# A router by token, with the top two found by counting, in a one-core decoder trunk

**Profiler page.** One profiled execution on the slowest core, in us unless ns is written; L12 is line 12 of the kernel. 1 busy time (PEld: TensorE's weight loads), 2 busy tenths in 40 slices (PEclk: granted clock), 3 DMA queues, 4 the chain that ended last, 5 costly groups with the idle time before them and its releaser, 6 DMA issues.

```text
span 1626.3 us, 22500 instructions
## 1 busy us (share of the span) xinstructions
PE 1593.3 (98%) x8342; PEld 1347.3 (83%) x8342; DVE 1250.1 (77%) x976; ACT 1009.5 (62%) x899; POOL 111.5 (7%) x125
## 2 busy tenths in 40 slices
PE   9999999999999998999999999999999999999996
PEld 9899888888888987888888888888888888888884
DVE  6787567545447558987987987987987988988987
ACT  6645564343434554776776776766767767767763
POOL 2487000000000000300000000000000000000000
PEclk9999999999999999999999999999999999999998
DMA  8484147655545534999999999999999999999990
GB/s 292 156 282 133 53 159 245 223 175 194 195 179 190 174 129 153 373 394 386 381 378 343 383 383 334 383 387 338 383 384 332 389 381 332 387 386 329 388 389 26
DMA packets 204828, 467.61 MB, mean 288 GB/s; under 512 B 12016, under 2 KB 18416, under 8 KB 204784
## 3 DMA queue, kind: packets, MB, share of 16 engines
q1 hardware_dynamic: 201744, 460.60, 77.8%
q10 hardware_dynamic: 2336, 4.29, 0.8%
q0 software_dynamic: 704, 2.10, 0.3%
HBM read 457.51 MB, written 9.45 MB: 287 GB/s over the span
## 4 chain that ended last, share of the span: by engine, by line
PE 82%; DVE 9%; POOL 4%; issue 3%; ACT 1%; DMA 0%; DVEq 0%; SPq 0%; POOLq 0%; ACTq 0%
PE ps L1063 24%; PE ps L1065 24%; PE ps L1064 23%; DVE w_lo L1766 2%; PE ps L1488 2%; POOL X L530 2%; DVE w_lo_more L1766 2%; POOL ab L525 1%; PE ps L1097 1%; PE ps L1099 1%; PE ps L1100 1%; PE ps L1382 1%; DVE X L1812 1%; DVE X L1809 1%; DVE X L1793 1%
## 5 line engine op out<-in xcount | busy, mean ns | idle before, releaser
L1766 DVE TENSOR_TENSOR w_lo<-raw,w_hi 128x2048 fp32r<-128x2048 f32 x237 | 539.9, 2300 | 120.6 <-ACT w_hi L600 118.7
L600 ACT ACTIVATE w_hi<-raw 128x2048 fp32r<-128x2048 f32 x236 | 448.3, 1913 | 90.0 <-PE ps L1065 42.9
L1766 DVE TENSOR_TENSOR w_lo_more<-raw,w_hi_more 128x2048 fp32r<-128x2048 f32 x191 | 428.8, 2285 | 8.4 <-ACT w_hi_more L600 8.3
L600 ACT ACTIVATE w_hi_more<-raw 128x2048 fp32r<-128x2048 f32 x191 | 358.5, 1909 | 5.1 <-DMA raw<-in_moe_w_down 2.9
L888 ACT ACTIVATE hTh<-ps 128x512 fp32r<-128x512 f32 (+1 forms) x62 | 39.7, 640 | 297.5 <-PE ps L1488 297.5
L1063 PE MATMUL ps<-w_hi,xeh 128*128 128x512 f32 x480 | 187.6, 391 | 3.4 <-DVE xel L2232 2.0
L1065 PE MATMUL ps<-w_hi,xel 128*128 128x512 f32 x480 | 186.8, 389 | 0.0
L1064 PE MATMUL ps<-w_lo,xeh 128*128 128x512 f32 x480 | 186.8, 389 | 0.0
L1063 PE MATMUL ps<-w_hi_more,xeh 128*128 128x512 f32 x416 | 166.5, 400 | 0.0
L1065 PE MATMUL ps<-w_hi_more,xel 128*128 128x512 f32 x416 | 162.4, 390 | 0.0
L1064 PE MATMUL ps<-w_lo_more,xeh 128*128 128x512 f32 x416 | 162.2, 390 | 0.0
(11 more groups left out here) (349 smaller groups left out, 2768.0 us busy)
## 6 DMA issues: line engine op xcount, KB each, us to landing
raw<-in_moe_w_gate SPq DMA_DIRECT2D x112, 1024.0 KB, 7.9
raw<-in_moe_w_up SPq DMA_DIRECT2D x112, 1024.0 KB, 8.1
raw<-in_moe_w_down SPq DMA_DIRECT2D x112, 1024.0 KB, 7.2
raw<-in_gdn_w_in SPq DMA_DIRECT2D x23, 1024.0 KB, 5.9
raw<-in_ffn_w_gate SPq DMA_DIRECT2D x14, 1024.0 KB, 6.0
raw<-in_ffn_w_up SPq DMA_DIRECT2D x14, 1024.0 KB, 5.9
raw<-in_ffn_w_down SPq DMA_DIRECT2D x14, 1024.0 KB, 5.2
raw<-in_sb_w_in SPq DMA_DIRECT2D x12, 1024.0 KB, 5.4
```

Source lines behind the costliest of these rows:

```text
L600: nc.scalar.activation(unit_hi(j), raw_slot(j), ACT.Copy).then_inc(hi_done, 1)
L1766: V.tensor_tensor(unit_lo(j), raw_slot(j), unit_hi(j).bitcast(F32), ALU.subtract).then_inc(lo_done, 1)
```

**Old kernel.**

| what | value |
|---|---|
| median of 3 runs | 1632.53 us |
| the profiled execution's own time | 1628.11 us |
| its span in the profile | 1626.3 us |
| TensorE matmul (PE) busy | 1593.3 us, 98% of the span |
| VectorE (DVE) busy | 1250.1 us, 77% |
| ScalarE (ACT) busy | 1009.5 us, 62% |
| GpSimd (POOL) busy | 111.5 us, 7% |
| HBM read | 457.51 MB, 287 GB/s over the span |
| share of PE in the chain that ended last | 82% |

**Computes.**

```python
def swiglu(x, w_gate, w_up, w_down):
    return (jax.nn.silu(x @ w_gate) * (x @ w_up)) @ w_down

def moe_swiglu(x, router, w_gate, w_up, w_down):
    B, S, D = x.shape                      # 1, 256, 1024
    xt = x.reshape(-1, D)
    logits = (xt @ router).astype(jnp.float32)          # 256 x 8
    top_val, top_idx = lax.top_k(logits, TOP_K)         # TOP_K = 2
    gates = jax.nn.softmax(top_val, axis=-1)
    combine = jnp.sum(jax.nn.one_hot(top_idx, N_EXPERTS, dtype=jnp.float32) * gates[..., None], axis=1)
    combine = combine.astype(x.dtype)
    y = jnp.zeros_like(xt)
    for e in range(N_EXPERTS):                          # inner width 3584
        y = y + combine[:, e:e + 1] * swiglu(xt, w_gate[e], w_up[e], w_down[e])
    return y.reshape(B, S, D)
```

**Patch.**

- Logits: the token activations are now the stationary operand and the router weights (high and low side by side) the moving one, so the logits come out with tokens on the partitions, without a transpose. High and low sums are added as they are read.
- Choice: for each logit it is counted how many of the eight are greater, or equal with a lower index; a place under 2 is chosen. The two one-hot tables are made later from the places.
- Ranks: `mask`, `LT` and `ONES` are now fp32r.
- Rows of round 0: ScalarE copies the normalized rows to `Xh`, GpSimd subtracts to `Xl`, both fp32r; the gather multiplies each by `pick` (fp32r), into two sets of banks (4 to 7), so that `xeh` and `xel` are both plain copies. Clearing banks 4 to 7 moves into round 0.
- Order: slot arithmetic (`dispatch`) moves from ahead of the first chunk to behind the third, `gates` from behind the first to behind the fifth; ScalarE's Exp moves behind its fourth chunk. The load of `meta` is issued by GpSimd instead of SyncE.

```diff
@@ -547,6 +555,13 @@
                   .then_inc(zn_done, 1)
+            for n, (t, w) in enumerate(((0, slice(0, D)), (1, slice(0, 512)), (1, slice(512, D)))):
+                if n == 0:
+                    pool.wait_ge(ln_dve[2].sem, ln_dve[2].after("b11"))
+                pool.wait_ge(xh_done, n + 1)
+                nc.gpsimd.tensor_tensor(Xl[:, t, w], X[:, t, w], Xh[:, t, w].bitcast(F32), ALU.subtract).then_inc(xl_done, 1)
+
+
             pool.wait_ge(zeroed, 16 * (ROUNDS + 1))
...
@@ -560,6 +575,8 @@
...
                       .then_inc(meta_sent, 16)
+            pool.wait_ge(meta_sent, 16 * TOPK * NT)
+            nc.gpsimd.dma_start(meta[:], meta_by_slot.rearrange("(r p) c -> p r c", p=P)).then_inc(meta_in, 16)
             nc.gpsimd.iota(tokens[:], pattern=[[1, SEQ]], base=1, channel_multiplier=0,
...
@@ -606,6 +623,27 @@
...
                                          ACT.Copy).then_inc(xt_hi, 1)
+
+            def row_high(t, w):
+                nc.scalar.activation(Xh[:, t, w], X[:, t, w], ACT.Copy).then_inc(xh_done, 1)
+
+            def last_normalized(th, banks):
+
+                nc.scalar.activation(warm[:, 2], rw[:, 0, 0:1], ACT.Sqrt, scale=0.0)
+                for t in range(NT):
+                    act.wait_ge(ln_dve[2].sem, ln_dve[2].after(f"ag{t}"))
+                    nc.scalar.activation(sdev[:, t], mv[:, t, 1:2], ACT.Sqrt, bias=LN_EPS).then_inc(ln_act[2].sem, 1)
+                    for half in range(2):
+                        if t == 1:
+                            act.wait_ge(ln_dve[2].sem, ln_dve[2].after(f"b1{half}"))
+                            row_high(1, slice(512 * half, 512 * half + 512))
+                        act.wait_ge(xt_pe, 12 + 2 * t + half + 1)
+                        nc.scalar.activation(th[:, 4 * half:4 * half + 4, t * P:(t + 1) * P],
+                                             ps[:, banks[t] + half, :].rearrange("p (k s) -> p k s", s=P),
+                                             ACT.Copy).then_inc(xt_hi, 1)
+                    if t == 0:
+                        act.wait_ge(ln_dve[2].sem, ln_dve[2].after("b01"))
+                        row_high(0, slice(0, D))
             def layer_norm(k, th=None, banks=None):
@@ -988,12 +1026,20 @@
...
             hi(U_MOE)
-            layer_norm(2, xTh, (2, 6))
+            nc.scalar.activation(counting[:, 0, :], LT, ACT.Copy).then_inc(R_act.sem, 1)
+            nc.scalar.activation(counting[:, 1, :], ONES, ACT.Copy).then_inc(R_act.sem, 1)
+            last_normalized(xTh, (2, 6))
             act.wait_ge(ln_dve[2].sem, ln_dve[2].after("b11"))
             load_ln(3)
-            for k in range(1, 6):
+            for k in range(1, 4):
+                hi(U_MOE + k)
+            for half in range(2):
+                act.wait_ge(K_pe.sem, K_pe.after(f"x{half}"))
+                nc.scalar.activation(xeh[:, 4 * half:4 * half + 4, :].rearrange("p k s -> p (k s)"), ps[:, 4 + 2 * half, :],
+                                     ACT.Copy).then_inc(K_act.sem, 1)
+            for k in range(4, 6):
                 hi(U_MOE + k)
@@ -1033,14 +1079,20 @@
...
                 chunk(FC * r, units(U_MOE + 1, FC * r), FC * r, before_silu, ahead)
-                with act.Fori(1, FC - 1) as c:
+                if ahead:
+                    with act.Fori(1, 4) as c:
+                        chunk(FC * r + c, units(U_MOE - 1, FC * r + c), FC * r + c)
+                    gate_ratio()
+                with act.Fori(4 if ahead else 1, FC - 1) as c:
                     chunk(FC * r + c, units(U_MOE - 1, FC * r + c), FC * r + c)
...
                 expert_rows(r + 1)
-            expert_rows(0)
-            act.wait_ge(R_dve.sem, R_dve.after("df"))
-            nc.scalar.activation(rs["ex"][:], rs["df"][:], ACT.Exp).then_inc(R_act.sem, 1)
+            def gate_ratio():
+                act.wait_ge(R_dve.sem, R_dve.after("df"))
+                nc.scalar.activation(rs["ex"][:], rs["df"][:], ACT.Exp).then_inc(R_act.sem, 1)
+
+            nc.scalar.activation(warm[:, 0], rw[:, 0, 0:1], ACT.Silu)
             round_(0, ahead=True)
...
@@ -1626,8 +1678,11 @@
...
                 for k in range(4 * half, 4 * half + 4):
-                    last = split3(ps[0:NE, 0, w], rwh[:, k, :], rwl[:, k, :], xTh[:, k, w], xTl[:, k, w], k == 0 and t == 0,
-                                  k == KD - 1)
+                    nc.tensor.matmul(ps[:, 0, t * 2 * NE:(t + 1) * 2 * NE], xTh[:, k, w],
+                                     rwhl[:, k].rearrange("p a e -> p (a e)"), start=k == 0 and t == 0, stop=False,
+                                     skip_group_check=True)
+                    last = nc.tensor.matmul(ps[:, 0, t * 2 * NE:t * 2 * NE + NE], xTl[:, k, w], rwh[:, k, :], start=False,
+                                            stop=k == KD - 1, skip_group_check=True)
                 return last
...
@@ -1644,21 +1699,17 @@
...
             logits(1, 1).then_inc(R_pe.sem, 1)
-            busy(1, 5)
-            pe.wait_ge(R_dve.sem, R_dve.after("lgT"))
-            for t in range(NT):
-                last = nc.tensor.transpose(ps[:, 1, t * NE:(t + 1) * NE], lgT[:, t * P:(t + 1) * P], IDENT[0:NE, 0:NE])
-            last.then_inc(R_pe.sem, 1)
-            busy(4, 16)
-            clear(range(4, 8))
+            busy(1, 11)
+            pe.wait_ge(R_act.sem, R_act.after("ones"))
             pe.wait_ge(R_dve.sem, R_dve.after("mask"))
-            mask = rt["mask"]
-            nc.tensor.matmul(ps[:, 2, 0:NE], LT, mask[:, 0, :], start=True, stop=True)
-            nc.tensor.matmul(ps[:, 2, NE:2 * NE], LT, mask[:, 1, :], start=True, stop=False)
-            nc.tensor.matmul(ps[:, 2, NE:2 * NE], ONES, mask[:, 0, :], start=False, stop=True).then_inc(R_pe.sem, 1)
-            nc.tensor.matmul(ps[:, 3, 0:NE], ONES, mask[:, 0, :], start=True, stop=False)
-            nc.tensor.matmul(ps[:, 3, 0:NE], ONES, mask[:, 1, :], start=False, stop=True).then_inc(R_pe.sem, 1)
+            lt, ones = counting[:, 0, :], counting[:, 1, :]
+            nc.tensor.matmul(ps[:, 2, 0:NE], lt, mask[:, 0, :], start=True, stop=True)
+            nc.tensor.matmul(ps[:, 2, NE:2 * NE], lt, mask[:, 1, :], start=True, stop=False)
+            nc.tensor.matmul(ps[:, 2, NE:2 * NE], ones, mask[:, 0, :], start=False, stop=True).then_inc(R_pe.sem, 1)
+            nc.tensor.matmul(ps[:, 3, 0:NE], ones, mask[:, 0, :], start=True, stop=False)
+            nc.tensor.matmul(ps[:, 3, 0:NE], ones, mask[:, 1, :], start=False, stop=True).then_inc(R_pe.sem, 1)
+            busy(1, 6)
             def expert_rows(r, half):
@@ -1670,11 +1721,12 @@
             def first_rows(half):
-                for k in range(4):
-                    c = (4 * half + k) * P
-                    for t in range(NT):
-                        last = nc.tensor.matmul(ps[:, half, k * P:(k + 1) * P], X[:, t, c:c + P], pick[:, t, :], start=t == 0,
-                                                stop=t == NT - 1)
+                for i, rows_split in enumerate((Xh, Xl)):
+                    for k in range(4):
+                        c = (4 * half + k) * P
+                        for t in range(NT):
+                            last = nc.tensor.matmul(ps[:, 4 + 2 * half + i, k * P:(k + 1) * P], rows_split[:, t, c:c + P],
+                                                    pick[:, t, :], start=t == 0, stop=t == NT - 1)
                 last.then_inc(K_pe.sem, 1)
...
@@ -1703,10 +1755,10 @@
             def round_(r, before_turn):
-                pe.wait_ge(K_act.sem, K_act.after("h1", r))
-                pe.wait_ge(K_dve.sem, K_dve.after("l1", r))
                 n0 = FC * r
                 for half in range(2):
+                    pe.wait_ge(K_act.sem, K_act.after(f"h{half}", r))
+                    pe.wait_ge(K_dve.sem, K_dve.after(f"l{half}", r))
                     wide(U_MOE + half, n0, half, (0,), xeh, xel)
...
@@ -1741,10 +1793,15 @@
...
                 down_units(U_MOE + 4, n0 + FC - 1, n0 + FC - 1, hTh2, hTl2)
+            def clear_outputs():
+                pe.wait_ge(R_dve.sem, R_dve.after("tot"))
+                clear(range(4, 8))
+
             pe.wait_ge(R_dve.sem, R_dve.after("pick1"))
+            pe.wait_ge(xl_done, 3)
             for half in range(2):
                 first_rows(half)
-            round_(0, lambda: pe.wait_ge(R_dve.sem, R_dve.after("st")))
+            round_(0, clear_outputs)
             pe.wait_ge(R_dve.sem, R_dve.after("ni"))
...
@@ -2246,57 +2303,62 @@
...
             step("ba", V.tensor_scalar(base[:], first, -float(P), float(P * (NE - 1)), ALU.mult, ALU.add))
-            dve.wait_ge(R_pe.sem, R_pe.after("lgT"))
-            step("lgT", V.tensor_copy(lgT, ps[0:NE, 0, 0:SEQ]))
             idx = iota[:, 0:NE].unsqueeze(1).broadcast_to([P, NT, NE])
             dve.wait_ge(R_pe.sem, R_pe.after("lg"))
-            step("lg", V.tensor_copy(rt["lg"][:].rearrange("p t e -> p (t e)"), ps[:, 1, 0:NT * NE]))
```

(116 more changed lines are left out.)

2 lines of the change are left out of this document (removed).

**Predicted.** TensorE was taken to bound the kernel, busy 199.44 of 200 us, so only an earlier first expert matmul could win: about 634.2 instead of 639.12 us. 1632.5 minus 4.9 gave 1627.6 us, range 1623.5 to 1632.

**After the run.** New time over old: 0.9985, so close to no change.

Over 20 runs the changed kernel takes 1627.3 us (1624.52 to 1630.98), the kernel before, timed beside it, 1630.88 us (1628.09 to 1635.25). The ratio is 0.9985, 95% interval 0.9978 to 0.9992, that is about 2.4 us (1.3 to 3.6) faster; the two medians lie 3.6 us apart. The profiled execution took 1626.29 us with a span of 1624.3 us, 2.0 us less than the span before.

A forecast was written before the change was run, and what follows sets the result against it.

The forecast's parts named there:

- First expert matmul 4.9 us earlier: End of the serial router chain: expert work would start at about 634.2 us instead of 639.12, the whole forecast gain.
- Gather of 3.6 us at full clock: Gathering round 0's rows: the same 32 instructions, single-pass at 0.11 us each, 3.6 us instead of 5.47.
- picks at 630.3: End of the router's choice and ranking: the pick tables would be finished near 630.3 us instead of 632.14.
- Mask at 628.9 us: Router choice: without transpose back and by counting in some 1.8 us, the mask would come 1.4 us earlier than 630.33.
- GpSimd's subtraction, without entering the sum: Low parts of round 0's rows, made on GpSimd: should finish before the picks and add no time.
- Rank matmuls 0.4 us shorter: Between mask and picks: single-pass rank matmuls may save another 0.4 us.
- Copy and subtraction behind the gather saved: Between gather and first expert matmul: nothing is subtracted and copies run behind matmuls, where 1.46 us were idle.
- Slot arithmetic later, counted as zero: Slot arithmetic moved from between the first splits to a stage where VectorE has spare time: counted as zero.
- Transfers restart earlier: Start of the expert stage: with slot arithmetic no longer between the first splits, transfers would restart earlier; no size given.

**Why the prediction was right in its time and wrong in its reason.**

The forecast was 1627.6 us, a gain of 4.9 us or 0.3% made entirely by an earlier first expert matmul. The changed kernel took 1627.3 us. The time agrees by chance. The forecast started from 1632.5 us, the median of three runs, and the kernel before took 1630.88 us over 20 runs; the measured gain is 2.4 us by the ratio, half of the forecast one. And it was made at a place where the forecast expected nothing, while the place it relied on gave nothing.

**The main cause of the gain is at the boundaries between rounds.** The diff also lets each expert round start its first unit when the first half of the gathered rows is copied and subtracted, instead of waiting for both halves. In the kernel before, TensorE stood still there seven times; a round took 121.11 us, after the change 120.53, so seven rounds gained 4.07 us. With these waits alone in the kernel before, the ratio was 0.9976 (0.9965 to 0.9987), as good as the whole change with 0.9985 (0.9978 to 0.9992). With only these waits put back in the changed kernel, seven rounds took 847.82 us again instead of 843.74, and the kernel was 0.34% slower than before. The forecast read TensorE as busy 199.44 of 200 us in the steady state and took that as no room; the 0.56 us that are missing in that window are the recorded idle of the two boundaries in it, 0.28 us each. From round to round each boundary cost 0.58 us, seven times.

**"First expert matmul 4.9 us earlier" is the step that failed.** Measured from the first transpose of the normalized rows it came 23.82 us behind that mark before and 24.18 us after. Its parts:

- *Gather of 3.6 us at full clock.* It took 6.72 us, because TensorE was granted 1.2 GHz (0.50) from about 627 to 644 us. The estimate for full clock was good: with the logits put back in their old form the clock stayed at 2.4 GHz and the same 32 matmuls took 3.63 us. The forecast assumed the clock instead of asking what the new work ahead of the gather would do to it. Its own terms also give 633.9 us (picks at 630.3, gather 3.6) where it wrote 634.2; it named no source for the 0.3 us.
- *The new logits cost the clock.* In the old form 128 tokens move past 8 weight columns, in the new one 16 and 8 columns move past 128 tokens. In the kernel before with this form alone the clock fell at the end of the logits, which it had not done there, and the kernel was 0.15% slower (1.0015, 1.0006 to 1.0025), though a transpose and a copy were gone: the mask was there at 631.17, but the rank matmuls waited until 632.49 behind dummy matmuls that ran at the low clock. That this was so in its slower executions is not shown, as the trace is of one of the two quickest. With the old form put back in the changed kernel, the first expert matmul came at 20.12 us instead of 24.18, and the ratio to the kernel before was 0.9965 instead of 0.9985; that kernel also had five dummy matmuls more, whose share no run shows. Nor is the narrow form the whole reason: with 13 dummy matmuls in TensorE's gaps the clock held through the narrow logits and fell within 2.02 us of idle for the mask. The Trainium skill (TensorE: Matmul & The Clock Gate, section "What's actually happening") says that the array is throttled by default and activity releases the throttle. By that rule what TensorE does ahead of a serial stretch bears on the clock of it. The traces agree in part: 0.50 was granted right behind the thin logits and 1.00 behind the wide ones, but later, from 632 to 642 us, TensorE was recorded as busy 2.00 of every 2.00 us and the clock stayed at 0.50.
- *Mask at 628.9 us.* It was written at 631.14. Some 1 us of that is the execution itself, which reached the router 1.01 us later; the logits, ending at the low clock, cost another 0.7, and the first counting step took 0.99 us where its twin took 0.28. "GpSimd's subtraction, without entering the sum" was thus wrong too: its end at 629.61 us is where the slow step ends. With the old logits put back in the changed kernel GpSimd ended at 634.51 us, 0.1 us after the same step began, and the step took 0.29 us; there `base`, the step ahead of the copy of the logits, was slow instead, 1.17 us where it took 0.17 in the kernel before. The Trainium skill (SBUF — State Buffer, section "SBUF: two separate sides") describes the port pair shared by VectorE and GpSimd as an exclusive lock, against which a VectorE operation with two SBUF inputs can block in full. The 0.99 us beside 0.28 agree with that; no run moved the subtraction alone.
- *Rank matmuls 0.4 us shorter.* From the mask to the finished picks it took 1.81 us before and 1.83 us after, at the low clock; with the clock up, in the kernel with the old logits put back, 1.53 us. Then the gather waited another 0.8 us behind six dummy matmuls, which took 1.42 us at the low clock and 0.88 us at the full one.
- *Copy and subtraction behind the gather saved.* Right: the 1.46 us of idle are gone, and no wait stands ahead of the first expert matmul. Part of this needs only the split wait: with it alone in the kernel before, the first expert matmul came at 22.11 us.
- *Slot arithmetic later, counted as zero.* It cost nothing: it lies in one block of VectorE of 3.2 us (689.72 to 692.93 us), and TensorE waits nowhere behind it (0.2 us in all over the expert stage). But the move is worth something that the forecast didn't count. In the kernel before with the split wait alone the arithmetic stood in its old place and the first expert matmul came 1.7 us sooner. There VectorE was late with the product of the first chunk, TensorE waited 1.98 us for it instead of 0.67, and round 0 lost that start again. In the changed kernel this wait is 0.22 us. No run moved the arithmetic alone.
- *Transfers restart earlier.* They didn't: the next weights were issued 26.1 us behind the first transpose before (641.39 us) and 27.5 us behind it after (643.80); with the old logits put back, where the gather ended earlier, it was 23.4 us. No wait of TensorE came of it.

**The sum as measured in the profiles:** router and round 0 cost 1.63 us (142.88 to 144.51), seven rounds gained 4.07, the tail gained 0.5 (it was as short in the kernel before with only the new logits), the stretch ahead of the router, which is the same work, came out 1.0 us longer; together 2.0 us less, as the spans say.

What stays open: why the clock, once low, stays low for 17 us in the changed kernel but 3.4 us in the trace of the kernel before with only the new logits. Behind the fall there, 21 dummy matmuls ran without a pause, in the changed kernel 11; no run changed that number alone. With 13 dummy matmuls in TensorE's gaps the fall only moved from 627 to 630 us, and the stretch was still over 13 us. Each kernel has one trace, so the lengths of these stretches are single observations. The mean clocks fit a long stretch in the changed kernel as a rule: 0.986 to 0.990 in all its 20 executions, against 0.992 to 0.995 in 22 of 27 executions of the kernel before and 0.989 or 0.990 in the other five; some 14 us more at half clock are 0.004 of the span. Nor is it explained why the changed kernel with the waits put back lost 5.5 us against the kernel before where its router and rounds account for about 2; its trace has 4.3 us of extra time ahead of the router, at a lower clock, and five of its six executions had a mean clock of 0.984 to 0.986.

**What to carry to other kernels.**

A loop that reads as 99.7% busy can still hold the gain: look at the one instruction per round that waits, multiply by the rounds, and ask whether it needs all of what it waits for. And cost a step ahead of a serial stretch by what it leaves the clock at, not by its own length: here 0.9 us of transpose and copy removed left the first expert matmul 4 us later than with them put back. Dummy matmuls that fit a wait at full clock can outlast it at half clock, and then stand in the chain themselves. And where the head of a chain gets shorter, look at what the other engines still have to do behind it: the 1.7 us that the split wait alone won ahead of round 0 were lost again in it, behind a late VectorE. When a forecast of a few microseconds comes out right, compare the marks inside the trace before believing its reason.

**What the hardware showed that was not expected.**

- Matmuls of 16 and 8 moving columns, issued back to back, were followed by a granted clock of 0.50; the same sums with 128 moving columns were not, although TensorE was busy for less of the stretch (4.8 of the last 6.5 us up to the end of the logits, against 5.2). With dummy matmuls in the gaps (6.2 of 6.5) the clock held through the narrow ones too, and fell in the 2.02 us of idle that came later.
- The low clock then held through work that left TensorE almost no idle time: windows with PE busy 2.00 of 2.00 us were at 0.50 from 632 to 642 us.
- A VectorE step of 128x128 took 0.99 and 1.10 us with GpSimd's 128x512 subtractions at work, 0.28 us without; one of 128x8 took 1.14 to 1.17 us beside them and 0.17 us in the kernels that don't have them.
- The stretch ahead of the router, the same program in all kernels, took between 615.3 and 621.2 us, the longer ones with a lower granted clock in the first 200 us (0.99 in the shortest, 0.96 in the longest). A difference of 0.2% in the total can't be read from one execution.
